# A norm's eight squares added on VectorE and summed by one matmul with ones, with new ranks and leads in the schedule

### What is the reference?

```python
def rmsnorm(x, g):
    xf = x.astype(jnp.float32)
    y = xf * lax.rsqrt(jnp.mean(xf * xf, axis=-1, keepdims=True) + EPS)
    return (y * g.astype(jnp.float32)).astype(x.dtype)

def conv_ffn(h, prev, w_up, w_conv, b_conv, w_down):
    g, a = jnp.split(h @ w_up, 2, axis=-1)
    gc, new_prev = causal_dwconv3(g, prev, w_conv)
    return (jax.nn.silu(gc + b_conv) * a) @ w_down, new_prev

def trunk(x, ...):
    for i in range(DEPTH):
        x = x + mixer(rmsnorm(x, g_mix[i]), ...)      # by i % 3
        x = x + conv_ffn(rmsnorm(x, g_ffn[i]), ...)
    return rmsnorm(x, g_final), ...
```

### What was edited?

VectorE also adds the eighth square, so seven additions instead of six, the last of which writes the bf16 sum; ScalarE writes the eighth square to an f32 buffer of the two that squares 1 to 6 use, not to `H` in bf16; and `stat` is one matmul, which waits for the last addition. The two plain norms keep their eight matmuls. The ranks of most kinds of pieces, `LEAD` and `SLAG` have other values.

```diff
-LEAD = 110
-SLAG = 56
+LEAD = 118
+SLAG = 72
...
-RANK = {"stat": 1, "rsq": 1.5, "nrm": 2, "y": 4, "res": 0.5, "acc": 3, "lastacc": 2.5, "sq": 4.5, "lastsq": 5, "vcp": 3.5,
-        "gmul": 1, "aid": 1.5, "amul": 3.5, "head": 4.5, "taps": 2.5, "silu": 0, "umul": 0, "vsq": 3, "vsum": 2.5, "vrs": 0.5,
-        "vn": 3, "sb": 1.5, "bmul": 1, "lastres": 4, "zhi": 4, "zlo": 3, "pool": 4.5, "phin": 1.5, "phout": 5, "xin": 0,
-        "yst": 0, "mm": 3, "ogrp": 3, "bv": 3, "bs": 4, "cg": 3, "pz": 3, "py": 1.5, "sfin": 0, "sfout": 0,
+RANK = {"stat": 1, "rsq": 4, "nrm": 2, "y": 3.5, "res": 2.5, "acc": 3, "lastacc": 1, "sq": 4.5, "lastsq": 5, "vcp": 2.5,
+        "gmul": 1, "aid": 1.5, "amul": 3.5, "head": 0.5, "taps": 3, "silu": 1.5, "umul": 1, "vsq": 0, "vsum": 4, "vrs": 5,
+        "vn": 4.5, "sb": 1.5, "bmul": 1, "lastres": 1.5, "zhi": 1.5, "zlo": 0.5, "pool": 4.5, "phin": 3.5, "phout": 1, "xin": 0,
+        "yst": 0, "mm": 3, "ogrp": 3, "bv": 3, "bs": 0.5, "cg": 3, "pz": 3, "py": 1, "sfin": 0, "sfout": 0,
         "pfout": 0, "spin": 0, "spout": 0, "cvout": 0}
...
-                         takes="sq" if 0 < c < 7 and not plain else None, signals=("sq",), c=c, t=t, name=name, pi=pi,
+                         takes="sq" if c and not plain else None, signals=("sq",), c=c, t=t, name=name, pi=pi,
...
-            elif c < 7 and not plain:
-                last = self.add("acc", key + (c,), "dve", self.cost(t, 0.7, 0.3), after=[last, s, both if c == 6 else None],
-                                rank="lastacc" if c == 6 else "acc", gives=s, signals=("acc",), c=c, t=t, pi=pi, name=name)
+            elif not plain:
+                last = self.add("acc", key + (c,), "dve", self.cost(t, 0.7, 0.3), after=[last, s, both if c == 7 else None],
+                                rank="lastacc" if c == 7 else "acc", gives=s, signals=("acc",), c=c, t=t, pi=pi, name=name)
...
-            self.add("stat", key, "pe", self.cost(t, 0.43, 0.12), after=[last, s], takes="st",
+            self.add("stat", key, "pe", self.cost(t, 0.2158, 0.06), after=[last], takes="st",
...
-                    w.wait_ge("acc", O.count("acc", "acc", *p.key, 6))
-                    e.matmul(PS[:, d["place"], 0:n], lhsT=ONES[:, :], rhs=H[:, 6, t0:t0 + n], start=True, stop=False)
-                    w.wait_ge("sq", O.count("sq", "sq", *p.key, 7))
-                    e.matmul(PS[:, d["place"], 0:n], lhsT=ONES[:, :], rhs=H[:, 7, t0:t0 + n], start=False,
+                    w.wait_ge("acc", O.count("acc", "acc", *p.key, 7))
+                    e.matmul(PS[:, d["place"], 0:n], lhsT=ONES[:, :], rhs=H[:, 7, t0:t0 + n], start=True,
                              stop=True).then_inc(S["grp"], 1)
...
-                    elif c < 7:
+                    else:
                         dst = SQ[d["place"]][:, 0:n]
-                    else:
-                        dst = H[:, 7, t0:t0 + n]
...
-                    dst = acc if c < 6 else H[:, 6, t0:t0 + n]
+                    dst = acc if c < 7 else H[:, 7, t0:t0 + n]
```

More of the change, by code:

```diff
@@ L1081, in dve_program @@
                         w.wait_ge("acc", O.count("acc", "acc", *p.key[:3], c - 1))
-                    if c == 6 and d["name"] == "f2" and t == 2:
+                    if c == 7 and d["name"] == "f2" and t == 2:
                         w.wait_ge("grp", O.count("grp", "cg", d["pi"], 2, "cg", 7, t))
                     acc = ACC[:, t0:t0 + n]
-                    dst = acc if c < 6 else H[:, 6, t0:t0 + n]
+                    dst = acc if c < 7 else H[:, 7, t0:t0 + n]
                     e.tensor_tensor(out=dst, in0=acc, in1=SQ[s.info["place"]][:, 0:n], op=ALU.add).then_inc(S["acc"], 1)
```

### What does the profiler show before the change?

How to read it: one execution, slowest core, us unless ns; L and a number is a source line. 1 busy time by engine, 2 the same in 40 slices (tenths; PEclk the granted TensorE clock), 3 DMA queues, 4 the chain that set the end, 5 groups by cost and what they waited for, 6 DMA issues and landing times.

```text
span 2740.9 us, 46342 instructions; the slowest of 8 cores (2726.2 to 2740.9 us)
## 1 busy us (share of the span) xinstructions
PE 2660.5 (97%) x14676; PEld 1313.7 (48%) x14954; DVE 1669.4 (61%) x2778; ACT 1261.3 (46%) x3163; POOL 387.9 (14%) x756
## 2 busy tenths in 40 slices
PE   6999999999999999999999999999999999999998
PEld 2555545555554555555554444444444544444443
DVE  5677536776378644677637776356654765457653
ACT  3366523466256642356624365224652654225641
POOL 3111110111110211111111111111111011111110
PEclk9999999999999999999999999999999999999999
DMA  9635672544740684454576745545556255554552
GB/s 165 91 55 81 61 85 47 86 67 69 77 75 22 107 79 66 65 74 67 68 74 163 117 67 76 72 70 85 75 76 87 35 87 74 76 81 66 85 78 71
DMA packets 152829, 213.85 MB, mean 78 GB/s; under 512 B 48656, under 2 KB 69264, under 8 KB 152080
## 3 DMA queue, kind: packets, MB, share of 16 engines
q0 software_dynamic: 102240, 185.64, 49.0%
q1 hardware_dynamic: 50352, 25.23, 5.3%
HBM read 384.12 MB, written 12.29 MB: 145 GB/s over the span
## 4 chain that ended last, share of the span: by engine, by line
PE 92%; DMA 3%; DVE 2%; issue 2%; ACT 0%; POOL 0%; SPq 0%; DVEq 0%; POOLq 0%; ACTq 0%
PE PS L801 59%; PE PS L812 29%; PE PS L834 2%; DMA WR<-wstream 1%; DMA POOLSC<-xT 1%; DVE H L1097 1%; DMA X<-xT 1%; PE PS L863 0%; DVE T L1202 0%; PE PS L877 0%; SPq L1361 0%; PE PS L827 0%; PE PS L878 0%; PE PS L825 0%; PE PS L820 0%
## 5 line engine op out<-in xcount | busy, mean ns | idle before, releaser
L801 PE MATMUL PS<-H,WR 128*128 128x512 bf16 (+1 forms) x9097 | 1751.8, 348 | 28.8 <-DVE H L1097 9.0
L801 PEld LDWEIGHTS PS<-H,WR 128*128 128x128 bf16 x9280 | 831.9, 98 | 892.9 <-issue 38.1
L812 PE MATMUL PS<-IN,WR 128*128 128x512 bf16 (+1 forms) x4391 | 858.2, 347 | 11.0 <-issue 5.0
L1227 POOL DMA_DIRECT2D WR<-wstream x710 | 375.0, 531 | 2268.7 <-PE PS L801 1340.3
L812 PEld LDWEIGHTS PS<-IN,WR 128*128 128x128 bf16 x4480 | 403.7, 98 | 433.6 <-issue 11.3
L1062 DVE SCALAR_TENSOR_TENSOR T<-G,PV,T 128x512 f32<-128x512 f32 (+1 forms) x520 | 347.8, 669 | 340.8 <-ACT T L949 314.1
L1065 DVE SCALAR_TENSOR_TENSOR T<-G,PV,T 128x512 f32<-128x512 f32 (+1 forms) x520 | 348.9, 671 | 56.9 <-DVE T L1062 3.6
L948 ACT COPY G<-PS 128x512 f32<-128x512 f32 (+1 forms) x440 | 230.2, 523 | 306.2 <-PE PS L801 299.7
L956 ACT ACTIVATE T<-T 128x512 f32<-128x512 f32 (+1 forms) x440 | 250.1, 570 | 257.9 <-DVE T L1065 255.1
L1133 DVE TENSOR_TENSOR X<-PS,X 128x512 f32<-128x512 f32 (+1 forms) x264 | 158.6, 604 | 298.7 <-PE PS L812 287.6
L1175 DVE TENSOR_TENSOR IN<-PS,T 128x512 bf16<-128x512 f32 (+1 forms) x440 | 265.5, 607 | 91.3 <-ACT T L956 66.1
(11 more groups left out here) (117 smaller groups left out, 896.8 us busy)
## 6 DMA issues: line engine op xcount, KB each, us to landing
WR<-wstream POOLq DMA_DIRECT2D x576, 256.0 KB, 4.5
WR<-wstream POOLq DMA_DIRECT2D x128, 224.0 KB, 4.1
yT<-X SPq DMA_DIRECT2D x32, 256.0 KB, 2.9
X<-xT SPq DMA_DIRECT2D x16, 256.0 KB, 8.2
WR<-wstream POOLq DMA_DIRECT2D x4, 1024.0 KB, 7.9
IN<-xT SPq DMA_DIRECT2D x14, 256.0 KB, 8.9
SF<-st_f SPq DMA_DIRECT2D x4, 352.0 KB, 13.3
o_f<-SF SPq DMA_DIRECT2D x4, 352.0 KB, 19.4
```

The costliest lines, as they stand in the source:

```text
L801: ins = e.matmul(PS[:, d["place"], 0:n], lhsT=wv[:, k, :], rhs=H[:, k, t0:t0 + n], start=k == 0, stop=k == KC - 1)
L812: ins = e.matmul(PS[:, d["first"].info["place"], 0:n], lhsT=wv[:, k - d["lo"], :], rhs=INNER[t][:, k, :], start=k == 0, stop=k == d["nk"] - 1)
L1227: e.dma_start(out=WR[:, lo:lo + a].rearrange("p (a b) -> p a b", a=2), in_=wstream[:, src:src + a].rearrange("p (a b) -> p a b", a=2)).the ...
```

### How fast was the old version?

| what | value |
| --- | --- |
| time before, median of 3 runs | 2741.11 us (2738.36 to 2743.61) |
| the profiled execution's own time | 2742.45 us |
| its span on the slowest core (core 2) | 2740.9 us (2726.2 to 2740.9 over the cores) |
| granted TensorE clock, mean of the core | 0.993 of full speed |
| TensorE busy | 2660.5 us (97%) |
| VectorE busy | 1669.4 us (61%) |
| ScalarE busy | 1261.3 us (46%) |
| GpSimd busy | 387.9 us (14%) |
| chain of work that ended last, TensorE's share | 92% |

### What did the forecast say?

The prediction took TensorE to bound the kernel and summed 2741.1 - 7.3 (matmuls) + 1.4 (two ends) - 1.5 (ranks and leads) = 2733.7 us, range 2719 to 2746 us.

### Faster or slower?

The edit hardly moved the run time (-0.29%).

The changed kernel's time is 0.9971 of the time before (95% interval 0.9960 to 0.9982), so 0.29% or some 7.9 us faster of 2741.11 us; the interval ends below 1, so the gain is clear of noise. (The ratio compares undisturbed runs; the others, with one die at a lower clock, are left out.) The forecast, 2733.7 us, is 0.9973 of the time before. Over the eight cores the spans of the profiled execution go from 2726.2 to 2740.9 us, median 2733.0, to 2715.2 to 2731.5 us, median 2724.5.

A forecast was written before the change was run, and what follows sets the result against it.

The forecast's parts named there:

- the matmuls: On TensorE, one of two matmuls with ones dropped from each of 40 norms: 7.3 us less, nearly all on the path.
- the two ends: At the kernel's start and end, where TensorE has nothing else, an added VectorE addition lengthens each chain by 0.7 us.
- the ranks: New ranks and leads reorder everything and can shrink or grow dips: 1.5 us of gain likeliest, 10 us allowed each way.
- TensorE bounds the kernel: Whole kernel: TensorE is busy 99.53 of 100 us in an undisturbed stretch, 90.09 in the poorest shown.
- The 41 additions cost nothing in the middle: In even stretches, VectorE's added additions, counted as 40 and 24 us in all, cost nothing; VectorE is busy 67.45 of 100 us.
- The rival: Where VectorE is 87% busy, additions and new ranks deepen four layer-border dips by 3 to 4 us each; near 2748 us; slower 0.18.

### Why was the prediction right?

**The main cause.** Most of the gain of 0.29% (7.9 us) comes from the 41 matmuls with ones that TensorE no longer does. With that second matmul alone dropped from the kernel before, and the order of all work kept, the time was 0.9971 of before (0.9951 to 0.9990), by the medians of the runs 5.1 us less; with the new arithmetic under the old ranks it was 0.9971 too, by the medians 5.3 us less. The rest points to the new order of the work: the changed kernel with its one matmul issued twice, so with as many matmuls as before, was still 3.5 us faster by the medians. The two parts, 5.1 and 3.5 us, add up to 8.6 us, and the medians of the runs behind the 0.29% differ by 8.7 us (2739.4 to 2730.7 us, timed apart from these). The ratios, each known to about 0.2%, do not separate the parts, so this split is the reading that fits best and not one that is shown.

**The sum came nearer than its terms.** It took 7.3 us off for the matmuls, added 1.4 us for the two ends and took 1.5 us off for the ranks, 7.4 us in all, against 7.9 measured. By the medians the matmuls are worth less than that and the order of the work more, so that the forecast of 2733.7 us lies within a microsecond of the measured ratio is in part luck.

**TensorE bounds the kernel: right.** TensorE's share of the chain that ended last went from 92 to 95%, and the time fell with its work. The 99.53 us of 100 that the prediction quoted for an undisturbed stretch understated it: on cores whose records are complete such a stretch is 100.00 us busy. The prediction read the slowest core, which lacks 278 of 14954 matmul records, as if the gaps were idle time. By that core TensorE's busy time even rose, 2660.5 to 2666.6 us, in a kernel that got faster; on complete cores it fell by 7.9 us.

**The matmuls are worth 7.3 us, nearly all of it on the path: right in kind, somewhat too high.** The prediction took 0.22 us back to back for a wide matmul, from the chain that ended last, not the 0.39 us of its record. A row of 49 matmuls near the end of the same chain agrees, 10.74 us or 0.22 us each:

```profile
2714.77 10.74 PE PS L812 x49
```

By records the wide ones alone would have come to 31 x 0.387 = 12.0 us. Dropping the matmuls alone cut busy time by 6.4 us and the time by 5.1 us by the medians (the ratio's interval, 0.9951 to 0.9990, allows 2.7 to 13.4 us). With the count of 41 norms (32 wide) the same sum is 32 x 0.22 + 9 x 0.055 = 7.5 us. So a microsecond or so was never on the engine, and another that was freed did not show in the time. The Trainium skill, "TensorE: Matmul & The Clock Gate", section "Wait — 56ns, not 53.3ns?", gives 215.7 ns from start to start for 512 columns at the full clock; the 0.22 us of the chain agrees. The same page of the Trainium skill, section "Single matmul latency", gives (398 + N) / 2.4 ns for one matmul of N columns, so 379 ns for 512 as an estimate; the last matmul of the chain, with nothing around it, shows 0.39 us before and after.

**The 41 additions cost nothing in the middle: right.** VectorE's busy time rose from 1669.4 to 1688.0 us, by 18.6 us where the prediction had 24. With the additions under the old ranks the time was that of the kernel that drops the matmuls without adding anything (0.9971 in both, medians 2731.5 and 2731.7 us), and TensorE's idle time 58.7 us against 58.2 before. The rival was that the additions and the new ranks deepen the dips where VectorE is most loaded, by 3 to 4 us at each of four. The additions alone do not: in 780 to 1000 us TensorE idles for 10.9 us with them under the old ranks, 10.4 before. With the new ranks that one dip did deepen, to 13.2 us, and the later ones closed.

**Each end grows by 0.7 us: right for the end, not seen at the start.** At the end TensorE's idle time after 2680 us rose from 11.8 to 12.9 us on complete cores, and the chain shows the 0.70 us addition between the last square and the last matmul. At the start TensorE's longest wait, for the first norm, rose from 14.1 to 14.9 us over the cores to 14.9 to 15.7 us; but the idle time of the first 62 us rose only from 26.0 to 26.2 us. TensorE waits for further norms there as well, for 7.0 to 9.2 us on complete cores before and 0.9 to 4.6 us after, so the waits of that stretch were dealt out anew; where the delay of the first norm went is not shown.

**The ranks are worth 1.5 us, give or take 10: inside the range, without a reason that held.** The 1.5 us had no working behind it, and VectorE's load where TensorE is poorest, which the prediction gave for it, is where the new order lost. The trace shows a trade: two dips closed, near 1400 us and in 2100 to 2200 us (idle time in 1470 to 2220 us down from 7.5 us to 0.5), while the idle time in 780 to 1000 us rose from 10.4 to 13.2 us, the variable wait in 300 to 420 us from 2.0 to 2.8, and the end by 1.1. In sum idle time fell by 1.0 us, 58.2 to 57.2. With the matmuls alone dropped it was 61.2 us in the one execution profiled. By the medians the new order is worth some 3.5 us when the number of matmuls is kept, which the ratio (0.9959 to 1.0015) leaves open. What the prediction did not see is that the ranks belong to the durations: with the old arithmetic they made the kernel slower, 1.004 of before (1.002 to 1.006).

### What carries over to other kernels?

Where one engine is full in every even stretch, price the work taken off it by the time between starts in the chain, not by the length of its records, and count it on a core whose records are complete: compare the count of matmuls with that of weight loads before reading idle time. Work moved to an engine with slack is paid only where the first engine has nothing else to do, here at the last norm. Priorities in a list scheduler are fitted to one set of durations: after a change in durations, test the change and the new priorities apart, since the same priorities lost 0.4% with the old arithmetic and seem to have gained a little with the new. Where a ratio cannot tell two parts of a gain apart, look whether the parts add up to the whole.

### What was not expected?

Adding a second matmul back into the changed kernel, in the same order, did not bring the time of the kernel before back: the ratio was 0.9987, and the median 3.5 us below the kernel before, though TensorE's busy time rose by the 6.4 us that dropping the matmul saves. The interval (0.9959 to 1.0015) is too wide to show a difference by itself; the closed dips after 1000 us, 0.4 us of idle time against 7.5 before, are where it would come from.

The Trainium skill, "Perfetto Trace Analysis", section "Identifying the Most-Contended Engine", warns that the busy share of matmuls is a poor measure of how close a kernel is to its limit. Here it was also a poor measure between two traces of nearly the same kernel, for another reason, the missing records: 2660.5 us before on the slowest core and 2666.6 after, where six complete cores show a fall of 7.9 us.
